# Emission order of three interleaved generators by estimated readiness, with PSUM bank pools per stream

## The diff under test

`run_all` no longer takes the streams in turn. A piece is recorded first, then the stream is chosen whose first recorded operation has the earliest estimated start, and its whole piece is emitted. The estimate is a small model in the emitter: a fixed cost for each engine, a hop between engines, a latency for a DMA. Each chain has two PSUM banks of its own and the front has four. The chains' output is no longer held in a reserved bank but copied to SBUF (`obuf`) by ScalarE. The order inside a stream and the boundary between visits are as they were.

```diff
+        self.pools = {"c0": [0, 1], "c1": [2, 3], "front": [4, 5, 6, 7]}
...
+    EST = {"pe": 190.0, "act": 350.0, "dve": 490.0, "pool": 660.0, "sp": 60.0}
+    HOP = 120.0
+    DMA_LAT = 2500.0
+    def _est_ready(self, e, reads, writes):
+        t = self.t_eng[e]
+        for b in reads:
+            if b.w is not None:
+                t = max(t, self.t_fin.get(self._dep_key(b.w), 0.0) + self.HOP)
+        for b in writes:
+            if b.w is not None:
+                t = max(t, self.t_fin.get(self._dep_key(b.w), 0.0) + self.HOP)
+            for d in b.r.values():
+                t = max(t, self.t_fin.get(self._dep_key(d), 0.0) + self.HOP)
+        return t
+
+    def peek(self, recs):
+        for r in recs:
+            return self._est_ready(r[1], r[-2], r[-1])
+        return 0.0
+
+    def emit(self, recs):
+        for r in recs:
+            if r[0] == "op":
+                self.op(r[1], r[2], r[3], r[4])
+            else:
+                self.dma(r[1], r[2], r[3], r[4], r[5])
...
     def bank(self):
+        if self.pool is not None:
+            idxs = self.pools[self.pool]
+            b = self.banks[idxs[self.pool_i[self.pool] % len(idxs)]]
+            self.pool_i[self.pool] += 1
+            return b
...
     def op(self, e, fn, reads=(), writes=()):
+        if self.rec is not None:
+            self.rec.append(("op", e, fn, tuple(reads), tuple(writes)))
+            return None
+        t0 = self._est_ready(e, reads, writes)
...
+        self.t_eng[e] = t0 + self.EST[e]
+        self.t_fin[dep] = self.t_eng[e]
...
-                pO = kb.reserve()
+                pO = kb.bank()
...
-                res[hp] = pO
+                kb.cp("act", C.obuf, C.obuf[:, :], pO, pO[:, 0:HW])
+                res[hp] = C.obuf
...
-                kb.cp("act" if hp == 0 else "dve", o1t, o1t[:, hp * HW:(hp + 1) * HW], pOs[hp], pOs[hp][:, 0:HW])
-                kb.release(pOs[hp])
+                kb.cp("pool" if hp == 0 else "dve", o1t, o1t[:, hp * HW:(hp + 1) * HW], pOs[hp], pOs[hp][:, :])
...
+        def advance(gp):
+            g, pool = gp
+            recs = []
+            done = False
+            prev = kb.pool
+            kb.pool = pool
+            while not recs and not done:
+                kb.rec = []
+                try:
+                    next(g)
+                except StopIteration:
+                    done = True
+                recs = kb.rec
+                kb.rec = None
+            kb.pool = prev
+            return recs, done
+
         def run_all(gens):
-            gens = list(gens)
-            while gens:
-                for g in list(gens):
-                    try:
-                        next(g)
-                    except StopIteration:
-                        gens.remove(g)
+            streams = []
+            for g in gens:
+                recs, done = advance(g)
+                if recs or not done:
+                    streams.append([g, recs, done])
+            rr = 0
+            while streams:
+                best = min(range(len(streams)), key=lambda i: (kb.peek(streams[i][1]), (i - rr) % len(streams)))
+                st = streams[best]
+                kb.emit(st[1])
+                if st[2]:
+                    streams.pop(best)
+                else:
+                    st[1], st[2] = advance(st[0])
+                    if not st[1] and st[2]:
+                        streams.pop(best)
+                rr += 1
```

More of the change, by code:

```diff
@@ L52, in __init__, with _dep_key @@
         self.reserved = set()
+        self.pool = None
+        self.pools = {"c0": [0, 1], "c1": [2, 3], "front": [4, 5, 6, 7]}
+        self.pool_i = {k: 0 for k in self.pools}
+        self.rec = None
+        self.t_eng = {e: 0.0 for e in self.eng}
+        self.t_fin = {}
+    EST = {"pe": 190.0, "act": 350.0, "dve": 490.0, "pool": 660.0, "sp": 60.0}
+    HOP = 120.0
+    DMA_LAT = 2500.0
+    def _dep_key(self, dep):
+        return ("dma", dep[3], dep[2]) if dep[0] == "dma" else (dep[0], dep[1])
+    def _est_ready(self, e, reads, writes):
[19 more added lines that the diff above has]
+                self.dma(r[1], r[2], r[3], r[4], r[5])
     def sb(self, shape, dtype, name=None):
@@ L120, in dma @@
     def dma(self, q, out, in_, reads=(), writes=()):
+        if self.rec is not None:
+            self.rec.append(("dma", q, out, in_, tuple(reads), tuple(writes)))
+            return None
+        t0 = self._est_ready(q, reads, writes)
         b = writes[0] if writes else reads[0]
@@ L131, in dma @@
         dep = ("dma", b.dsem, b.dcnt, b.name)
+        self.t_eng[q] = t0 + self.EST["sp"]
+        self.t_fin[self._dep_key(dep)] = t0 + self.DMA_LAT
         for x in writes:
@@ L481, in __init__ @@
                 for nm in ("kn", "vb", "kbg", "kd", "qs", "qd", "knT", "qsT", "qdT", "Nb", "Zb", "Nk", "Zk", "Xb", "Yb",
-                           "Cb", "Eb", "U1b", "U2b", "wT", "vnew", "intraT"):
+                           "Eb", "U1b", "wT", "vnew", "intraT"):
                     setattr(self, nm, kb.sb([128, HW], BF16, n + nm))
-                for nm in ("dg", "Ds", "DT", "u_"):
+                for nm in ("dg", "Ds", "DT", "u_", "obuf"):
                     setattr(self, nm, kb.sb([128, HW], F32, n + nm))
@@ L752, in own_out_scan2 @@
             for hp in range(2):
-                kb.tt("dve", osum, osum[:, hp * HW:(hp + 1) * HW], o1r, o1r[:, hp * HW:(hp + 1) * HW], pOs[hp], pOs[hp][:, 0:HW], ALU.add)
-                kb.release(pOs[hp])
+                kb.tt("dve", osum, osum[:, hp * HW:(hp + 1) * HW], o1r, o1r[:, hp * HW:(hp + 1) * HW], pOs[hp], pOs[hp][:, :], ALU.add)
             for hh in range(4):
@@ L810, in build_program @@
         assert len(order) == N1 + N2
-        run_all([front(order[0][0], order[0][1], fsets[0])])
+        kb.pool = "front"
+        run_all([(front(order[0][0], order[0][1], fsets[0]), "front")])
         for n_, (ds, vis) in enumerate(order):
@@ L816, in build_program @@
             res = [None, None]
-            gens = [gdn_chain(ds, vis, own, chains[0], res, F), gdn_chain(ds, vis, own, chains[1], res, F)]
+            gens = [(gdn_chain(ds, vis, own, chains[0], res, F), "c0"), (gdn_chain(ds, vis, own, chains[1], res, F), "c1")]
             if n_ + 1 < len(order):
-                gens.append(front(order[n_ + 1][0], order[n_ + 1][1], fsets[(n_ + 1) % 2]))
+                gens.append((front(order[n_ + 1][0], order[n_ + 1][1], fsets[(n_ + 1) % 2]), "front"))
             run_all(gens)
@@ L824, in build_program @@
                 own_out_scan2(res, sidx, F)
+        kb.pool = None
         barrier()
```

## What the kernel has to compute

```python
h = _rms(x, norm1_w[l]) * (1.0 + sc1) + sh1
aq, ak, av, dqkv, dz, db, da = _split_proj(h @ w_in[l])
...
qkv = _short_conv(dqkv, conv_w[l])            # 5-tap depthwise convolution, then SiLU
dn_q, dn_k, dn_v = _l2n(qkv[:, :, 0]), _l2n(qkv[:, :, 1]), qkv[:, :, 2]
beta, gdec = _gdn_gates(db, da, a_log[l], dt_bias[l])
for d in range(N_DIR):                        # forward and backward scan
    ...                                       # per chunk:
    decay = exp(where(incl, gc_i - gc_j, -inf))
    lower = where(strict, kb @ kc.T * decay, 0)
    t_inv = inverse(eye + lower)
    u = t_inv @ (vc * beta); w = t_inv @ (kb * exp(gc))
    v_new = u_i - w_i @ s
    s_new = s * exp(gl_i) + kd_i.T @ v_new
    o_i = qd_i @ s + intra_i @ v_new
o_dn = _rms(o_dn, dn_norm_w[l]) * silu(z)
mixed = concatenate([o_attn, o_dn]) @ w_out[l]
x = x + g1 * mixed
x = x + g2 * (square(relu(norm2(x) @ w_mlp1)) @ w_mlp2)
```

## The kernel as it stood

| | us |
|---|---|
| time, median of 2 runs | 10536.34 (10530.23 to 10542.46) |
| the profiled execution, its own time | 10554.73 |
| its span, slowest core | 10553.4 |
| spans of the 8 cores | 10508.6 to 10553.4 |
| PE busy | 5276.8 (50%) |
| VectorE (DVE) busy | 4027.7 (38%) |
| ScalarE (ACT) busy | 4208.4 (40%) |
| GpSimd (POOL) busy | 735.7 (7%) |
| mean granted TensorE clock, slowest core | 0.641 |

### Profiler output for the unedited kernel

One profiled execution on the slowest core, in us unless ns is written; L12 is line 12 of the kernel. 1 busy time (PEld: TensorE's weight loads), 2 busy tenths in 40 slices (PEclk: granted clock), 3 DMA queues, 4 the chain that ended last, 5 costly groups with the idle time before them and its releaser, 6 DMA issues.

```text
span 10553.4 us, 134625 instructions; the slowest of 8 cores (10508.6 to 10553.4 us)
## 1 busy us (share of the span) xinstructions
PE 5276.8 (50%) x36346; PEld 3132.7 (30%) x36346; DVE 4027.7 (38%) x8193; ACT 4208.4 (40%) x12213; POOL 735.7 (7%) x1192
## 2 busy tenths in 40 slices
PE   5244444444444444444444444434443488888777
PEld 2233332333323333332333332322232122223344
DVE  0444444444444444444444444444444100111222
ACT  0233333333333433433434343333333488885111
POOL 0011001110011010000000000000000000000000
PEclk7555555555555655565655556556565689988777
DMA  4100000000000000000000000000002400001222
GB/s 148 44 14 15 17 15 12 15 17 15 17 10 17 11 19 16 15 16 14 19 11 14 21 9 20 14 19 16 19 16 61 157 2 2 2 3 47 102 96 100
DMA packets 102219, 316.21 MB, mean 30 GB/s; under 512 B 36512, under 2 KB 49120, under 8 KB 87280
## 3 DMA queue, kind: packets, MB, share of 16 engines
q1 hardware_dynamic: 93968, 261.46, 7.5%
q0 software_dynamic: 7520, 46.14, 1.3%
HBM read 273.83 MB, written 33.72 MB: 29 GB/s over the span
## 4 chain that ended last, share of the span: by engine, by line
PE 36%; DVE 27%; ACT 16%; issue 13%; DMA 5%; POOL 1%; DVEq 1%; ACTq 1%; SPq 0%; POOLq 0%
PE psb L140 32%; DVE s_sgt L440 7%; PE psb L144 4%; ACT s_PT L154 3%; DVE s_t L168 2%; DVE s_hb L158 2%; ACT s_junk L154 2%; DMA s_wst<-w 2%; DVE s_c0Xb L158 2%; DMA s_xt<-xs 1%; DVE s_SstC L168 1%; DVE s_rc L942 1%; ACT s_sgt L154 1%; DVE s_sgt L162 1%; DVEq L95 1%
## 5 line engine op out<-in xcount | busy, mean ns | idle before, releaser
L154 ACT ACTIVATE s_PT<-psb 128x512 bf16<-128x512 f32 x2112 | 1097.0, 595 | 402.6 <-PE psb L140 393.3
L144 PE MATMUL psb<-s_identb,s_hb 128*128 128x128 bf16 (+1 forms) x1600 | 135.8, 234 | 1659.5 <-DVE s_hb L158 1085.2
L140 PE MATMUL psb<-s_PT,s_Vs 128*65 128x512 bf16 x2112 | 818.4, 410 | 38.9 <-ACT s_PT L154 10.5
L440 DVE RECIPROCAL s_sgt<-s_sgt 128x512 f32<-128x512 f32 x232 | 777.9, 3353 | 24.3 <-DVE s_sgt L162 0.5
L140 PE MATMUL psb<-s_hT,s_wb 128*128 128x132 bf16 x7968 | 685.7, 264 | 24.7 <-ACT s_hT L173 24.7
L140 PEld LDWEIGHTS psb<-s_hT,s_wb 128*128 128x128 bf16 x7968 | 666.0, 122 | 41.9 <-issue 38.2
L144 PEld LDWEIGHTS psb<-s_identb,s_hb 128*128 128x128 bf16 (+1 forms) x1600 | 106.5, 118 | 1706.2 <-issue 1706.2
L942 DVE RECIPROCAL s_rc<-s_osb 1x512 f32<-1x512 f32 x32 | 107.0, 3344 | 1069.1 <-ACT s_osb L173 1068.6
L140 PE MATMUL psb<-s_g,s_tri 128*128 128x4 f32 x200 | 55.9, 350 | 879.2 <-DVE s_g L162 879.2
L140 PE MATMUL psb<-s_QTs,s_KTd 64*128 64x512 bf16 x2112 | 433.3, 410 | 78.2 <-DMA s_QTs<-qT_s 78.2
L154 ACT ACTIVATE s_sgt<-psb 128x512 f32<-128x512 f32 x232 | 138.6, 597 | 787.4 <-DVE s_cv L158 492.2
(11 more groups left out here) (296 smaller groups left out, 12068.0 us busy)
## 6 DMA issues: line engine op xcount, KB each, us to landing
s_w2s<-w2b_s SPq DMA_DIRECT2D x64, 1024.0 KB, 5.1
s_xt<-xs SPq DMA_DIRECT2D x100, 512.0 KB, 4.5
s_rp<-rope SPq DMA_DIRECT2D x66, 640.0 KB, 4.2
s_wst<-w POOLq DMA_DIRECT2D x32, 1024.0 KB, 6.6
s_wmst<-wmod SPq DMA_DIRECT2D x6, 4096.0 KB, 17.2
s_wst<-win SPq DMA_DIRECT2D x4, 2832.0 KB, 10.5
w2b_s<-s_w2c POOLq DMA_DIRECT2D x16, 512.0 KB, 3.0
s_xo<-xown SPq DMA_DIRECT2D x16, 512.0 KB, 3.5
```

The costliest lines, as they stand in the source:

```text
L140: return self.op("pe", lambda g: g.matmul(out_ap, lhsT_ap, rhs_ap, start=start, stop=stop), reads=[lhsT_b, rhs_b], writes=[out_b])
L144: return self.op("pe", lambda g: g.transpose(out_ap, in_ap, id_ap), reads=[in_b, id_b], writes=[out_b])
L154: return self.op("act", lambda g: g.activation(out_ap, in_ap, func, **kw), reads=[in_b] + list(extra_reads), writes=[out_b] + list(extra_w ...
L440: kb.op("dve", lambda g: g.reciprocal(sgt[:, :], sgt[:, :]), reads=[sgt], writes=[sgt])
```

## A guess before measuring

The prediction took latency in the order of emission, not any engine, to bound the visits. From 10536 us it took 800 for overlap and added 25 for output copies, giving about 9760 us, range 9350 to 10300.

## Measured

New time over old: 1.0816, so slower.

| | before | after |
|---|---|---|
| time, median of runs side by side | 10538.39 us (10528.83 to 10585.46) | 11394.94 us (11373.57 to 11451.57) |
| ratio, 95% interval | | 1.0816 [1.0792, 1.0839] |
| span of the profiled core | 10553.4 us | 11468.8 us |
| the visits end (first load of K for attention) | 8128.8 us | 8971.7 us |
| PE / DVE / ACT busy | 5276.8 / 4027.7 / 4208.4 us | 5405.3 / 3983.2 / 4263.9 us |

The changed kernel takes 857 us more (medians). In the two profiled executions the difference is 915 us: the stage of the visits ends 843 us later, and the stages behind it, whose instructions are the same, take 2497.1 us in place of 2424.6. These last 72.5 us stand beside a granted clock of 0.79 in place of 0.81 there. The profiled execution of the changed kernel was itself 75 us above the median, so they are not counted to the change.

What follows compares the result with a forecast made beforehand.

Steps and rivals of the forecast that it cites:

- latency in the order of emission: In the stage of the 100 visits, claimed as the bound of each 70.3 us visit, in three parts; no engine bounds it.
- The change lets a chain move several pieces during one piece of the front: In each visit, the claimed way for chain work to go under the front, where before each chain moved one piece.
- the last 21 us of a visit: From 3055.5 to 3076.4, the rest of the chains emitted alone; a part was to go under the stretch before it.
- the 26 us before: From 3029.2 to about 3055.5: projection, convolution and SiLU with 3.36 us reciprocals, each chain moving one piece per front piece.
- 8 us of 70.3 per visit: Claimed gain from overlapping chains and front in a visit, counted as half of the possible; 800 us over 100 visits.
- the first 23 us: Start of a visit, norm and attention projection alone; claimed unchanged, the norm being one piece begun by a DMA and blocking ACT.
- The copies of the output, put at 25 us: Added ACT work for the chains' output: 64 copies of about 0.4 us each, 25 us in all.
- The waits that two banks per chain were feared to make: In the chains, a doubling level's second product waits for the addition reading the first bank; no separate size given.
- The rival named: Front pieces win nearly every tie, pool waits stall PE, nothing overlaps: some 10840 us; slower by over 2% given 0.06.
- Its price, 3 us a visit: Time added to each visit if the front wins nearly every tie and pool waits stall PE in order.

## Afterwards

### Why the prediction was wrong

**The main cause.** The changed kernel is slower, 11395 us against 10538, because choosing the stream by the estimated start of its next piece emits the front of the next visit almost whole before the two chains of small products. The queues then have little of the chains to run while the front waits for itself, and the chains run alone afterwards, 34.4 us of one visit in place of 23.9. With pieces taken in turns again and everything else of the change kept, the kernel took 10608 us, 1.0035 of the time before. With the whole front put first and no estimate, it took 11558 us. The table has the means over 98 visits of each kernel's profiled core, in us; "front" is from the norm to the last matmuls of the gates, "alone" from there to the next norm.

| | front | alone | visit |
|---|---|---|---|
| before | 48.9 | 28.6 | 77.5 |
| in turns, pools and copies of the change kept | 48.8 | 28.9 | 77.6 |
| four pieces of each chain for one of the front | 67.1 | 13.8 | 81.0 |
| changed, with 0.5 us added to the front's estimate | 48.0 | 32.5 | 80.5 |
| changed | 45.1 | 40.8 | 85.9 |
| changed, with measured matmul and DVE costs | 44.6 | 41.7 | 86.4 |
| the whole front first | 44.1 | 42.9 | 87.0 |

**Why the rule puts the front first.** A projection or convolution piece of the front is mostly 20 or 24 matmuls with a copy or SiLU on ACT and DVE behind them, and it is committed whole. In the model, PE comes free when the matmuls end, ACT only after the copy behind them. The front's next piece mostly begins on PE, the chains' next pieces mostly on ACT. So the front wins again by one hop and one copy, 120 + 350 ns. The model's estimated starts at four choices of one visit, in us of the model's own clock:

```
chain 0   chain 1   front    chosen
3546.63   3546.51   3546.04  front (projection)
3555.39   3554.65   3553.95  front (edges and first convolution)
3561.82   3561.82   3561.35  front (second convolution)
3567.90   3567.90   3567.43  front (gates)
```

In that visit 6 of the 45 pieces of chain 0 and 2 of chain 1 stand ahead of the front's last piece; taken in turns it would be 10 and 10. The margin to the nearer chain is 0.47, 0.70, 0.47 and 0.47 us. A constant of 0.5 us added to the front's estimate brought the time from 11395 to 10842 us. Measured matmul and DVE durations put in place of the guessed ones left it at 11483 us, so those guesses are not at fault. The two numbers that make the margin, 350 ns for an ACT copy and 120 for the hop, were left as they were; the trace has 0.49 us for the ACT copy of `s_preT`, which would widen the margin. An earliest start says nothing of what the piece will block, nor of which stream is the longer one.

**The steps of the prediction, one by one.**

- That the stage is bound by latency in the order of emission, with no engine full, was right: in one visit PE, DVE and ACT were busy 28.3, 32.2 and 26.4 us before and 30.6, 32.5 and 26.7 after, and the order alone made about 820 us.
- "The change lets a chain move several pieces during one piece of the front" was the step that failed first. The prediction does not follow the choice through one piece of the front. What is needed for that was in the diff and the kernel: the 24 matmuls move PE's clock, and the copy behind them puts ACT's 120 + 350 ns later still. The chains moved less than before, not more: 6 and 2 pieces ahead of the front's last one in place of 10 and 10.
- The gain, that a part of the last 21 us of a visit, the chains alone, goes under the 26 us before, 8 us of 70.3 per visit, did not come where the overlap was forced either. With four pieces of each chain for one of the front the kernel took 10923 us, 1.0355 of the time before: the chains alone lost 14.8 us a visit, and the front grew by 18.3. Sums of busy time (PE and DVE below 30 us in 47) allowed the packing; the in-order queues did not at this ratio, since many of a chain's pieces are a DVE step, and one that is emitted behind a SiLU piece waits for its reciprocal of 3.36 us. PE stood 5.49 us for one such copy. The Trainium skill, in "TensorE: Matmul & The Clock Gate" under "Architectural detail: the array is 16× 32×32, not 1× 128×128", calls the queues of ACT and DVE strict FIFO; the trace agrees, with that copy's input written by 3050.15 us and the copy made at 3055.28, 5.13 us later. DVE stood idle until 3050.49 and then took the SiLU's operations, emitted first. A milder ratio was not tried, so whether some part of the 8 us can be had stays open.
- That the first 23 us stay, since the norm begins with a DMA that looks ready at once, held in the main: the norm is emitted first in 69 of the 99 visits that have a next one, a piece of chain 0 in the other 30, and in the visit shown, from the norm to the first reciprocal it took 30.1 us (3052.01 to 3082.13) after, and 33.3 us (3009.15 to 3042.44) before.
- The copies of the output, put at 25 us, were not measured alone: copies and pools together cost about 37 us, with an interval of 8 to 64 (0.0008 to 0.0061 of 10564), which holds the 25. The waits that two banks per chain were feared to make were no loss that can be told apart from that.
- The rival named, that the front wins nearly every tie, was the right mechanism, and following the rule through one piece would have given it far more than 6%. Its price, 3 us a visit, was put on waits for banks. What it cost was the cover that one to one turns had given: in the mean of 98 visits 12.3 us more of chains alone, less 3.8 us of a denser front, 8.5 us a visit.

### What to carry to other kernels

When instructions of several streams are laid into in-order queues by a greedy rule, follow the rule by hand through one long piece before trusting it: compare the clock of the engine where each stream's next piece begins. Here the earliest start favoured the stream of long PE bursts and starved the long chains of small steps, which set the end of the visit. Two sums of busy time that would fit side by side show only that engines have room; whether the work fits depends on how many of the short steps must queue behind each long instruction, here a 3.36 us reciprocal. Ask also, inside one stream, which short piece stands behind a long one that it does not need, as the gates here stood behind two reciprocals.

### What the runs showed of the hardware

From 3052 to 3132 us, the visit of the changed kernel shown above, the granted clock of PE was above 0.50 (the 1.2 GHz level) in three of sixteen slices of 5 us: 0.67 and 1.00 in the two that hold most of the front's projection and its convolution, and 0.85 in the one behind them. It was 0.50 again in the next, in which PE ran nothing. In the stretch of the chains alone it was 0.50 in the three kernels that were taken apart so (the kernel before, the changed one, and the one with the whole front first: 23.9, 34.4 and 37.8 us long), so the small dependent products ran at the lower level there. DVE's reciprocal over 128x512 took 3.35 us, against 0.43 us for the addition of a constant over the same tile just before it (3081.60). Windows of the changed kernel, columns as above:

```profile
3072.00:3077.00 5.00, 5.00 (x62) 5.00 (x61) 0.00 (x0) 2.32 (x8) 0.00 (x0) 0.67 0.42 125
3077.00:3082.00 5.00, 3.54 (x59) 3.24 (x56) 0.87 (x3) 1.79 (x4) 0.00 (x0) 1.00 0.33 130
3082.00:3087.00 5.00, 0.10 (x5) 0.00 (x1) 4.07 (x3) 0.63 (x2) 0.00 (x0) 0.85 0.00 0
3087.00:3092.00 5.00, 0.00 (x0) 0.00 (x0) 4.62 (x5) 0.03 (x1) 0.00 (x0) 0.50 0.00 0
```
